# A weight stream stored as four blocks per unit: loads of one hybrid encoder layer in descriptors of 2048 bytes

## The diff under test

The host stores each unit as four blocks of 256 KB. A block holds, for all 128 partitions one after the other, one quarter (2048 bytes) of the partition's row. The tile in SBUF is what it was; the load reads, for each partition, four runs of 2048 bytes that lie 256 KB apart. The four small DMAs of the last unit each read one contiguous block of 256 KB in place of 2048 bytes out of each row of 8192.

```diff
+PIECES = 4
+PIECE = UNIT_ELEMS // PIECES
...
                 if u < LAST:
-                    sp.dma_start(w_raw[:, u % RING, :], src).then_inc(raw_loaded[u % RING], 16)
+                    sp.dma_start(w_raw[:, u % RING, :].rearrange("p (b n) -> p b n", b=PIECES),
+                                 src.rearrange("b p n -> p b n")).then_inc(raw_loaded[u % RING], 16)
                     return
                 for k in range(OUT_KT):
-                    part = slice(k * UNIT_ELEMS // OUT_KT, (k + 1) * UNIT_ELEMS // OUT_KT)
-                    sp.dma_start(w_raw[:, u % RING, part], src[:, part]).then_inc(last_loaded[k], 16)
+                    first = k * UNIT_ELEMS // OUT_KT
+                    part = slice(first % PIECE, first % PIECE + UNIT_ELEMS // OUT_KT)
+                    sp.dma_start(w_raw[:, u % RING, first:first + UNIT_ELEMS // OUT_KT],
+                                 src[first // PIECE, :, part]).then_inc(last_loaded[k], 16)
...
+def in_pieces(units):
+    return np.ascontiguousarray(units.reshape(-1, P, PIECES, PIECE).transpose(0, 2, 1, 3))
...
-    stream = given("stream", (len(UNITS) - OUT_UNITS, P, UNIT_ELEMS))
-    w_out = given("w_out", (OUT_UNITS, P, UNIT_ELEMS))
+    stream = given("stream", (len(UNITS) - OUT_UNITS, PIECES, P, PIECE))
+    w_out = given("w_out", (OUT_UNITS, PIECES, P, PIECE))
```

More of the change, by code:

```diff
@@ L1002, in weight_stream @@
     by_kind = {"wide": np.concatenate(wide), "deep": np.concatenate(deep)}
-    return np.stack([by_kind[kind][n] for kind, n in UNITS[:-OUT_UNITS]])
+    return in_pieces(np.stack([by_kind[kind][n] for kind, n in UNITS[:-OUT_UNITS]]))
+def in_pieces(units):
+    import numpy as np
+    return np.ascontiguousarray(units.reshape(-1, P, PIECES, PIECE).transpose(0, 2, 1, 3))
 def out_stream(w_out, half):
     w = w_out[:, half * HALF:(half + 1) * HALF].reshape(2, OUT_STEPS, 2, P, 2, OUT_PARTS, OUT_NB)
-    return w.transpose(5, 1, 3, 0, 2, 4, 6).reshape(OUT_UNITS, P, UNIT_ELEMS)
+    return in_pieces(w.transpose(5, 1, 3, 0, 2, 4, 6).reshape(OUT_UNITS, P, UNIT_ELEMS))
 def build_program(bacc):
```

## The computation

```python
h = rmsnorm(x, norm_w)
u = h @ w_in                       # 2048 x 14848, split into ten parts
aq, ak, av, az, rq, rk, rv, rz, ga, gr = split_cols(u)
o_a = window_attention(aq, ak, av, q_norm_w, k_norm_w, sinks)   # chunks of 64, window 128
o_r = retention(rq, rk, rv, ret_gn_w)                           # 8 heads, chunkwise
y_a = (o_a * silu(az)) @ w_br_attn
y_r = (o_r * silu(rz)) @ w_br_ret
x = x + (sigmoid(ga) * y_a + sigmoid(gr) * y_r) @ w_out
```

## The kernel as it stood

| what | value |
|---|---|
| time, median of 3 runs | 504.91 us (503.27 to 505.34) |
| the profiled execution: its time, the span of its slowest core | 504.97 us, 503.2 us |
| spans of the 8 cores | 498.5 to 503.2 us |
| granted TensorE clock, die 0 and die 1 (median of cores) | 0.974 and 0.973 |
| busy: TensorE matmul, VectorE, ScalarE | 396.5 us (79%), 96.3 us (19%), 72.0 us (14%) |
| DMA: packets, bytes, mean rate | 24212, 166.80 MB, 331 GB/s |
| from issue to landing of a 1 MB unit, median | 9.2 us |
| wait of the SyncE queue for the unit three places earlier (L310) | 388.0 us in 143 waits, and 12.9 us in 5 |
| wait of the SyncE queue at the issue line (L313) for TensorE | 2.2 us |

### Profiler output for the unedited kernel

How to read it: one execution, slowest core, us unless ns; L and a number is a source line. 1 busy time by engine, 2 the same in 40 slices (tenths; PEclk the granted TensorE clock), 3 DMA queues, 4 the chain that set the end, 5 groups by cost and what they waited for, 6 DMA issues and landing times.

```text
span 503.2 us, 4617 instructions; the slowest of 8 cores (498.5 to 503.2 us)
## 1 busy us (share of the span) xinstructions
PE 396.5 (79%) x1944; PEld 183.4 (36%) x1944; DVE 96.3 (19%) x175; ACT 72.0 (14%) x116; POOL 1.4 (0%) x6
## 2 busy tenths in 40 slices
PE   2489869799968969696949999988986766667576
PEld 2353243454415343342316543333323333212143
DVE  1644512452012110101004301010110020210100
ACT  1641210362011210101013201010010000000000
POOL 0000000000000000000000000000000000000000
PEclk9989979999998979799998999999999999998998
DMA  8999999999999999999999999999999999999995
GB/s 196 329 347 341 345 345 328 330 341 336 344 340 351 329 335 348 333 334 350 346 337 338 335 326 335 339 341 335 343 333 334 339 345 324 356 343 343 320 346 203
DMA packets 24212, 166.80 MB, mean 331 GB/s; under 512 B 2880, under 2 KB 3264, under 8 KB 4224
## 3 DMA queue, kind: packets, MB, share of 16 engines
q1 hardware_dynamic: 24128, 166.52, 98.1%
q0 software_dynamic: 64, 0.00, 0.0%
HBM read 166.24 MB, written 0.26 MB: 331 GB/s over the span
## 4 chain that ended last, share of the span: by engine, by line
DMA 91%; PE 5%; DVE 2%; ACT 1%; issue 1%; SPq 0%; DVEq 0%
DMA w_raw<-stream 87%; DMA w_raw<-w_out 4%; PE wide_acc L842 1%; PE wide_acc L823 1%; DVE w_lo L488 1%; PE deep_acc L775 1%; ACT w_hi L359 1%; PE deep_acc L777 1%; PE deep_acc L776 1%; ACT squares L371 0%; DVE hT_own L497 0%; SPq L310 0%; DVE hT_lo L505 0%; PE mis L745 0%; SPq L325 0%
## 5 line engine op out<-in xcount | busy, mean ns | idle before, releaser
L823 PE MATMUL wide_acc<-w_raw,hT_own 128*64 128x512 f32 x704 | 162.2, 599 | 15.1 <-DMA w_raw<-stream 15.1
L823 PEld LDWEIGHTS wide_acc<-w_raw,hT_own 128*64 128x64 f32 x704 | 46.1, 136 | 110.6 <-issue 81.1
L775 PE MATMUL deep_acc<-w_hi,hT_hi 128*128 128x512 f32 x80 | 39.0, 487 | 31.9 <-DVE w_lo L488 31.9
L488 DVE TENSOR_TENSOR w_lo<-w_raw,w_hi 128x1024 fp32r<-128x1024 f32 x24 | 28.5, 1222 | 128.3 <-ACT w_hi L359 128.1
L818 PE MATMUL wide_acc<-w_raw,uT 128*64 128x256 f32 x256 | 32.7, 399 | 17.0 <-DMA w_raw<-stream 17.0
L823 PE MATMUL wide_acc<-w_raw,grT 128*64 128x512 f32 x128 | 32.2, 632 | 16.0 <-DMA w_raw<-stream 16.0
L777 PE MATMUL deep_acc<-w_hi,hT_lo 128*128 128x512 f32 x80 | 36.7, 459 | 0.0
L776 PE MATMUL deep_acc<-w_lo,hT_hi 128*128 128x512 f32 x80 | 36.6, 458 | 0.0
L823 PE MATMUL wide_acc<-w_raw,gaT 128*64 128x512 f32 x128 | 31.0, 605 | 6.4 <-DMA w_raw<-stream 6.4
L775 PEld LDWEIGHTS deep_acc<-w_hi,hT_hi 128*128 128x128 f32 x80 | 18.8, 236 | 44.6 <-DVE w_lo L488 20.8
L359 ACT ACTIVATE w_hi<-w_raw 128x1024 fp32r<-128x1024 f32 x24 | 24.2, 1048 | 70.5 <-DMA w_raw<-stream 65.1
(11 more groups left out here) (123 smaller groups left out, 196.0 us busy)
## 6 DMA issues: line engine op xcount, KB each, us to landing
w_raw<-stream SPq DMA_DIRECT2D x148, 1024.0 KB, 9.2
w_raw<-w_out SPq DMA_DIRECT2D x7, 1024.0 KB, 9.3
x_s<-x SPq DMA_DIRECT2D x2, 512.0 KB, 6.4
x_s<-x SPq DMA_DIRECT2D x1, 1024.0 KB, 12.1
w_raw<-w_out SPq DMA_DIRECT2D x4, 256.0 KB, 7.4
res<-x_own SPq DMA_DIRECT2D x1, 256.0 KB, 9.1
out<-out_s SPq DMA_DIRECT2D x2, 128.0 KB, 4.4
tab<-tables SPq DMA_DIRECT2D x1, 146.0 KB, 4.4
```

The lines of the kernel that those rows point to most:

```text
L488: nc.vector.tensor_tensor(w_lo[:, s % W_SLOTS].rearrange("p k n -> p (k n)"), w_raw[:, u % RING, e * WIDE_KT * NB:(e + 1) * WIDE_KT * NB], ...
L775: nc.tensor.matmul(dst, hT_hi[:, kt, toks], hi, start=(kt == 0), stop=False)
L823: ins = nc.tensor.matmul(acc[a * CHUNK:(a + 1) * CHUNK, :], own_cols(pair, kt), w[:, k, a, :], start=first, stop=last)
```

## Expected

The prediction took weight loads to bound the kernel from first unit to last. With no added price per descriptor and room in issuing, its sum was no change in the likeliest case: 503.5 us, between 489 and 515 us.

## On the chip

New time over old: 1.066, so slower.

The changed kernel takes 537.34 us (median of 4 runs, 536.47 to 540.02) against 504.71 us before: a ratio of 1.066, with a 95% interval of 1.064 to 1.068. It is slower by 32.6 us. The profiled execution took 536.47 us, with a span of 534.7 us on its slowest core.

The account below looks back on a forecast made before the run.

Parts of the forecast that it names:

- What bounds the kernel: Whole span: weight loads bound it, DMA 91% of the chain of waits, a 1.05 MB unit every 3.08 us, 477 us.
- The price of a descriptor: DMA engines, read at 495 to 498 us: no added price; 355 against 341 GB/s, at most 19 us gained.
- The way to the other side: DMA engines: fixed price per descriptor, 5 ns each, 19 us in all, 524 us; slower by over 0.5% had chance 0.28.
- The room on the issuing side: Load issues: one of 512 descriptors takes at most about 2.34 us, below the 3.08 us in which a unit lands.
- The order of reading: Weight loads from memory: the change alters the order in which memory is read; no size of its own was given.

## Review

### Why the prediction was wrong

The change made the kernel slower because each descriptor costs its DMA engine about 9 ns that do not depend on its size, and the engines were busy all the time already. In the trace's records of single transfers, the commonest durations are 46, 84, 159 and 309 ns for 1024, 2048, 4096 and 8192 bytes, which is 37.5 ns for each 1024 bytes and about 9 ns besides. A row of 8192 bytes in four descriptors takes 4 times 84 ns in place of 309. For the eight rows that an engine moves of each unit that is 216 ns, and 33 us over 155 units; 32.6 us were measured, from 504.71 to 537.34.

- **What bounds the kernel: right.** The prediction said that the weight loads bound it throughout, with a unit of 1.05 MB every 3.08 us, so that what a unit gains or loses counts 155 times. It does: the rate mid-stream (120 to 220 us) went from 341 to 318 GB/s, or 0.22 us a unit, and 155 of these are 34 us, which covers the loss.
- **The price of a descriptor: the step that failed.** The prediction read from 3 us at the end of the kernel before, where the last unit is loaded in pieces of 2048 bytes, that the engines would move 355 GB/s if always busy, set this beside the 341 of the stream with pieces of 8192, and so put the price of a descriptor at nothing. The two rates were not taken under the same load. In the busy time of core 6 in the kernel before, that stretch looks like this:

```profile
core 6: us, PE busy (x) PEld busy (x) DVE busy (x) ACT busy (x) POOL busy (x), PEclk, DMA share, GB/s
...
495.00:498.00 3.00, 2.63 (x26) 1.45 (x22) 0.24 (x1) 0.00 (x0) 0.00 (x0) 1.00 0.34 124
```

  This core, for one, had nearly finished loading, and cores 0 to 5 moved between 0 and 114 GB/s. (Also, 100 of the 495 transfers of core 7 in these 3 us were of 1024 bytes, the store of the output.) The kernel after shows what that is worth with descriptors all of 2048 bytes, on core 7 and on core 6 near the end:

```profile
core 7: us, PE busy (x) PEld busy (x) DVE busy (x) ACT busy (x) POOL busy (x), PEclk, DMA share, GB/s
...
526.00:529.00 3.00, 2.29 (x22) 1.27 (x20) 0.00 (x0) 0.00 (x0) 0.00 (x0) 1.00 1.05 397
...
core 6: us, PE busy (x) PEld busy (x) DVE busy (x) ACT busy (x) POOL busy (x), PEclk, DMA share, GB/s
...
526.00:529.00 3.00, 1.94 (x12) 0.88 (x8) 0.42 (x1) 0.00 (x0) 0.00 (x0) 0.79 0.00 0
```

  The same descriptors that moved 318 GB/s mid-stream move 397 GB/s there, while core 6 loads nothing. The prediction named the difference in load ("some other cores had less to load by then") and went on without its size, which was larger than the price it looked for: from 318 to 397 GB/s is 25%, and the price took the rate from 341 to 318, 7%. The comparison that needed no equal load was that of single transfers: in the trace of the kernel before, the commonest durations were already 84 ns for 2048 bytes and 309 for 8192, 27 ns more for a row in four pieces.
- **The way to the other side: the right mechanism, at about half its size.** The prediction's strongest rival was a fixed price per descriptor, put at 5 ns and 19 us as an example. It is 9 ns and 33 us. The range ended at 515 us, below the 524 of this rival. The Trainium skill ("DMA: Bandwidth & Descriptors", "Why small descriptors are slow (HBM only)") states a fixed overhead of about 3 cycles per packet; with the 850 MHz that its section "Specifications" gives for the fabric that is an estimate of 3.5 ns (if the cycles are the fabric's), less than half of what the records show here. The Trainium skill ("DMA: Bandwidth & Descriptors", "Specifications") gives 512 bytes as the least transfer for full rate; the runs here disagree, since descriptors of 1024 bytes took the rate mid-stream from 341 to between 284 and 295 GB/s.
- **The room on the issuing side: right.** The prediction took an issue of 512 descriptors to need at most some 2.34 us of a unit's 3.08. It took 0.37 us of the queue's time, and with 1024 descriptors per unit it took no more; in the run that cut the tile in SBUF it took 0.54 us.
- **The order of reading: unpriced in the prediction, and free.** The prediction named the new order and put it at nothing without giving a reason, so that this came out is luck. With the old layout in memory and descriptors cut to 2048 bytes by the tile in SBUF, the kernel took 540.04 us; with whole rows that lie 256 KB apart it took 505.88 us, against 505.81 us for the kernel before on the same chip. With descriptors of 4096 and of 1024 bytes the change took 516.76 and (in one run) 587.30 us, so the loss follows the number of descriptors.

The price might have been hidden: had the memory alone set the pace, a longer time in the engine could have fallen into its waits. It was not hidden. Call what a transfer takes beyond the commonest duration of its size a stall; the stalls of a unit were 606 ns per engine before and 598 ns after, so the price came on top of them. Why they did not shrink stays open.

### What to carry to other kernels

In a kernel whose DMA engines are busy throughout, count descriptors as well as bytes: price a new size from single transfers of that size in the trace, by their commonest duration, and multiply by the number per engine. A run that is contiguous in memory still becomes several descriptors if its places in SBUF are apart. A rate taken from the last microseconds, when other cores have stopped loading, says little about the rate mid-stream.

### What the runs showed of the hardware

- A transfer on a DMA engine takes about 9 ns and 37.5 ns for each 1024 bytes: 46, 84, 159 and 309 ns for 1024, 2048, 4096 and 8192 bytes where nothing holds it up, and 9 ns for the 4 bytes of a semaphore's count.
- Stalls (what transfers take beyond these durations) made up about 0.6 us of each unit's 3.08 us on an engine, and stayed between 598 and 656 ns on the slowest cores (565 to 682 on any) while the size of the descriptors went from 8192 to 1024 bytes and the rate fell to 284 GB/s. Near the end of the kernel after, with core 6 at 0 GB/s, core 7 moved 397 GB/s, which leaves hardly any stalls. Other cores were still loading then: core 0 moved 293 and core 5 266 GB/s. Likewise, from 523 to 525 us cores 3 and 5 moved 410 and 406 GB/s while cores 2 and 4 were down to 36 and 18, and core 0 moved 335 beside core 1 at 289. That the stalls come from the loads of the neighbouring core (0 with 1, 2 with 3 and so on) fits this, but no run took those loads away by itself, and each core's time is counted from its own start.
- Rows of 8192 bytes read 256 KB apart ran at the rate of contiguous ones (337 and 341 GB/s, ratio of the times 1.0006).
